# A hybrid decoder layer on eight cores: the down-projection of the 64 sample tokens with its operands exchanged

## The diff under test

For tile 8 the down-projection takes the weights as the stationary operand, 128 x 128 at a time, and moves the 64 tokens: each step of 256 channels becomes two sums of 64 columns instead of one of 256 columns. The sums stand with channels on partitions in a new buffer `dsT` (128 x 16 x 64, float32), to which VectorE adds each group. In the last stage tile 8's part is done first, then tile 0, then sixteen float32 transposes bring `dsT` back to tokens on partitions, and VectorE adds them to `resid` in four pieces. Norm and store take the tiles in the order `TF` = (0, 8, 1, ..., 7), so tile 7 ends instead of tile 8.

```diff
--- before.py
+++ after.py
@@ -362,6 +362,7 @@
     w0flat = wblk[1].rearrange("p k n -> p (k n)")
     mkb = [w0flat[:, i * 1024:(i + 1) * 1024].rearrange("p (h m) -> p h m", h=4) for i in range(4)]
     mvb = [w0flat[:, (4 + i) * 1024:(5 + i) * 1024].rearrange("p (mt c) -> p mt c", mt=2) for i in range(4)]
+    dsT = Place(nc, W2_AT, W2_AT + 16384).put("dsT", [128, 16, TS], F32)
     wbo = wblk[2].rearrange("p k n -> p (k n)").rearrange("p (k n) -> p k n", k=4)
     F_END = Place(nc, W_AT, W_AT + 32768)
     F = Place(nc, W_AT, W_AT + 32768)
@@ -454,6 +455,8 @@
 
     PARTS = ((0, 0), (1, 0), (0, 1), (1, 1))
     FB = (10, 10, 8, 8, 8)
+
+    TF = (0, 8, 1, 2, 3, 4, 5, 6, 7)
     FR = (0, 1, 2, 3, 4, 5)
     R6 = (2, 3, 4, 5, 6, 7)
     RD, RS, RV, RL = (0, 1), (2, 3), (4, 5), (6, 7)
@@ -975,12 +978,31 @@
                 for i in range(9):
                     rows = trows(i)
                     b = pe_bank(ALL, ('fd', m, i), ('dve.x3', m, i))
+                    if i == 8:
+                        for c in range(2):
+                            mm = pe_acc(bank(b)[:, c * TS:(c + 1) * TS], ks(wdm[:, :, c * 128:(c + 1) * 128]),
+                                        ks(aT[:, 0:nf, HALF:TALL]), nf)
+                        mm.then_inc(*sig('pe.fd', m, i))
+                        continue
                     pe_acc(bank(b)[0:rows, 0:256], ks(aT[:, 0:nf, i * 128:i * 128 + rows]), ks(wdm),
                            nf).then_inc(*sig('pe.fd', m, i))
                 m += 1
         pe.wait_ge(*at('wl2', 7))
-        for i in range(9):
-            rows = trows(i)
+        for q in range(2):
+            b = pe_bank(ALL, ('fl', 8, q), ('dve.x4', 8, q))
+            for c in range(4):
+                mm = pe_acc(bank(b)[:, c * TS:(c + 1) * TS], ks(wdl[:, 2 + 2 * q + c // 2, :, c % 2 * 128:c % 2 * 128 + 128]),
+                            ks(aT[:, 0:8, HALF:TALL]), 8)
+            mm.then_inc(*sig('pe.fl', 8, q))
+        for i in range(8):
+            rows = 128
+            if i == 1:
+                pe.wait_ge(*at('dve.x4', 8, 1))
+                for j in range(4):
+                    b = pe_bank(ALL, ('ft', j), ('dve.x5', j))
+                    for c in range(4):
+                        mm = pe.transpose(bank(b)[0:TS, c * 128:(c + 1) * 128], dsT[:, 4 * j + c, :], identf)
+                    mm.then_inc(*sig('pe.ft', j))
             for q in range(2):
                 b = pe_bank(ALL, ('fl', i, q), ('dve.x4', i, q))
                 for k in range(8):
@@ -1375,16 +1397,16 @@
                 n += 1
 
     def act_final():
-        for t in range(9):
+        for p, t in enumerate(TF):
             rows = trows(t)
-            act.wait_ge(*at('dve.x4', t, 1))
-            if t >= 4:
-                act.wait_ge(*at('dve.yt', t - 4))
+            act.wait_ge(*(at('dve.x5', 3) if t == 8 else at('dve.x4', t, 1)))
+            if p >= 4:
+                act.wait_ge(*at('dve.yt', p - 4))
             act.activation(out=jk[0:rows], in_=resid[0:rows, t, :], func=AF.Square,
-                           accum_out=nst[0:rows, t % 4:t % 4 + 1]).then_inc(*sig('act.step'))
+                           accum_out=nst[0:rows, p % 4:p % 4 + 1]).then_inc(*sig('act.step'))
             act.wait_ge(*last('act'))
-            act.activation(out=nst[0:rows, 4 + t % 4:5 + t % 4], in_=nst[0:rows, t % 4:t % 4 + 1], func=AF.Sqrt, scale=1.0 / D,
-                           bias=eps_t[0:rows]).then_inc(*sig('act.std', 'fin', t))
+            act.activation(out=nst[0:rows, 4 + p % 4:5 + p % 4], in_=nst[0:rows, p % 4:p % 4 + 1], func=AF.Sqrt, scale=1.0 / D,
+                           bias=eps_t[0:rows]).then_inc(*sig('act.std', 'fin', p))
 
     def act_program():
         act_front()
@@ -1409,7 +1431,7 @@
         dve.tensor_tensor(out=out, in0=in0, in1=in1, op=op).then_inc(*sig(*(mark or ('dve.step',))))
 
     def dve_rstd(tag, t):
-        rows = NORM[tag][t][0] if tag != 'fin' else trows(t)
+        rows = NORM[tag][t][0] if tag != 'fin' else trows(TF[t])
         s4 = t % 4
         dve.wait_ge(*at('act.std', tag, t))
         dve.reciprocal(out=nst[0:rows, 8 + s4:9 + s4], in_=nst[0:rows, 4 + s4:5 + s4]).then_inc(*sig('dve.rstd', tag, t))
@@ -1881,26 +1903,47 @@
                     rows = trows(i)
                     r2 = resid[0:rows, i, cb * 256:(cb + 1) * 256]
                     dve.wait_ge(*at('pe.fd', m, i))
+                    if i == 8:
+                        d2 = dsT[:, 2 * cb:2 * cb + 2, :].rearrange("p c t -> p (c t)")
+                        if fb == 0:
+                            dve.tensor_copy(out=d2, in_=bank(B.of[('fd', m, i)])[:, 0:2 * TS]).then_inc(*sig('dve.x3', m, i))
+                        else:
+                            tt(d2, d2, bank(B.of[('fd', m, i)])[:, 0:2 * TS], ALU.add, 'dve.x3', m, i)
+                        continue
                     tt(r2, r2, bank(B.of[('fd', m, i)])[0:rows, 0:256], ALU.add, 'dve.x3', m, i)
                 m += 1
 
     def dve_final():
-        for t in range(10):
-            if t < 9:
+        def add(t):
+            for q in range(2):
+                r2 = resid[0:128, t, 1024 + q * 512:1536 + q * 512]
+                dve.wait_ge(*at('pe.fl', t, q))
+                tt(r2, r2, bank(B.of[('fl', t, q)]), ALU.add, 'dve.x4', t, q)
+
+        for q in range(2):
+            d2 = dsT[:, 8 + 4 * q:12 + 4 * q, :].rearrange("p c t -> p (c t)")
+            dve.wait_ge(*at('pe.fl', 8, q))
+            tt(d2, d2, bank(B.of[('fl', 8, q)])[:, 0:4 * TS], ALU.add, 'dve.x4', 8, q)
+        for p in range(10):
+            if p < 9:
+                t = TF[p]
+                if t == 8:
+                    for j in range(4):
+                        r2 = resid[0:TS, 8, j * 512:(j + 1) * 512]
+                        dve.wait_ge(*at('pe.ft', j))
+                        tt(r2, r2, bank(B.of[('ft', j)])[0:TS], ALU.add, 'dve.x5', j)
+                else:
+                    add(t)
+            if p == 1:
+                dve.wait_ge(*at('nfb'))
+            if p >= 1:
+                t = TF[p - 1]
                 rows = trows(t)
-                for q in range(2):
-                    r2 = resid[0:rows, t, 1024 + q * 512:1536 + q * 512]
-                    dve.wait_ge(*at('pe.fl', t, q))
-                    tt(r2, r2, bank(B.of[('fl', t, q)])[0:rows], ALU.add, 'dve.x4', t, q)
-            if t == 1:
-                dve.wait_ge(*at('nfb'))
-            if t >= 1:
-                rows = trows(t - 1)
-                r = resid[0:rows, t - 1, :]
-                dve_rstd('fin', t - 1)
+                r = resid[0:rows, t, :]
+                dve_rstd('fin', p - 1)
                 vchain()
-                dve.scalar_tensor_tensor(out=r, in0=r, scalar=nst[0:rows, 8 + (t - 1) % 4:9 + (t - 1) % 4], in1=nfb[0:rows],
-                                         op0=ALU.mult, op1=ALU.mult).then_inc(*sig('dve.yt', t - 1))
+                dve.scalar_tensor_tensor(out=r, in0=r, scalar=nst[0:rows, 8 + (p - 1) % 4:9 + (p - 1) % 4], in1=nfb[0:rows],
+                                         op0=ALU.mult, op1=ALU.mult).then_inc(*sig('dve.yt', p - 1))
 
     def dve_program():
         dve_front()
@@ -2184,9 +2227,9 @@
                 sp.dma_start(out=(o_mv if isv else o_mk)[mt * 128:(mt + 1) * 128, :], in_=mkvf[mt]).then_inc(*sig('mko%d' % mt, 2 * isv + mt, by=16))
         sp.wait_ge(*at('pe.ffn', 'fu', 21, 1, 2))
         sp.dma_start(out=nfb, in_=nfin.partition_broadcast(128)).then_inc(*sig('nfb', by=16))
-        for t in range(9):
+        for p, t in enumerate(TF):
             rows = trows(t)
-            sp.wait_ge(*at('dve.yt', t))
+            sp.wait_ge(*at('dve.yt', p))
             sp.dma_start(out=y[t * 128:(t + 1) * 128, :] if t < 8 else ys, in_=resid[0:rows, t, :]).then_inc(*sig('yo', t, by=16))
         for name in ('scv', 'ocv', 'kvout', 'kvold', 'ossm', 'hs0', 'hs1', 'hs2', 'hs3', 'mko0', 'mko1', 'yo'):
             sp.wait_ge(*E.total(name))
```

## The program it belongs to

```
def rmsnorm(x, w):
    xf = x.astype(jnp.float32)
    y = xf * lax.rsqrt(jnp.mean(xf * xf, axis=-1, keepdims=True) + EPS)
    return (y * w.astype(jnp.float32)).astype(x.dtype)

def ffn(h, lp):
    return (jax.nn.silu(h @ lp['w_gate']) * (h @ lp['w_up'])) @ lp['w_down']

# in layer(), for the prompts and for the samples alike
x = x + ffn(rmsnorm(x, lp['norm_ffn']), lp)
# at the end, D_MODEL = 2048, D_FF = 5632
y_prompt = rmsnorm(xp, norm_final)
y_sample = rmsnorm(xs, norm_final)
```

## Where the time went without the edit

| | |
|---|---|
| time, three runs | 2096.56, 2293.64, 2309.94 us (median 2293.64) |
| profiled execution: its time, its span | 2097.88 us, 2096.8 us (slowest core) |
| TensorE busy | 1808.1 us (86%) |
| VectorE busy, ScalarE busy | 830.0 us (40%), 612.3 us (29%) |
| chain that ended last: TensorE, DMA, VectorE | 66%, 9%, 8% |
| `ps<-wd,aT` matmuls 128x256 | 2736, 306.7 us busy |
| granted TensorE clock in the down-projections from 1439 us to 2053 us | 1.00 |
| sixteen 64x64 float32 turns at L824 | first starts 730.6 us, last 732.1 us |
| last stage (2053 to 2097 us): TensorE, VectorE busy | 31.18 us, 33.49 us |

### One profiled run, no edit

One profiled execution on the slowest core, in us unless ns is written; L12 is line 12 of the kernel. 1 busy time (PEld: TensorE's weight loads), 2 busy tenths in 40 slices (PEclk: granted clock), 3 DMA queues, 4 the chain that ended last, 5 costly groups with the idle time before them and its releaser, 6 DMA issues.

```text
span 2096.8 us, 33149 instructions; the slowest of 8 cores (2070.2 to 2096.8 us)
## 1 busy us (share of the span) xinstructions
PE 1808.1 (86%) x12380; PEld 1008.8 (48%) x12380; DVE 830.0 (40%) x1481; ACT 612.3 (29%) x918; POOL 319.0 (15%) x538
## 2 busy tenths in 40 slices
PE   2588898889874399895599999999999989999997
PEld 1244453434430144452344486446844764585464
DVE  1466765877756512507511132112301321141127
ACT  3798553555552200722910000000000000000004
POOL 0100113433320000022111001110201022011100
PEclk9799999999895599997899999999999999999999
DMA  9361255000068276559243336441643264145434
GB/s 236 71 141 48 47 82 89 1 1 1 1 99 270 74 150 124 124 86 151 42 70 60 56 51 106 74 73 26 92 80 61 38 105 68 34 62 103 79 81 170
DMA packets 72554, 174.41 MB, mean 83 GB/s; under 512 B 10544, under 2 KB 19504, under 8 KB 68784
## 3 DMA queue, kind: packets, MB, share of 16 engines
q0 software_dynamic: 55616, 111.24, 33.8%
q1 hardware_dynamic: 15776, 60.40, 8.8%
q10 hardware_dynamic: 1008, 0.67, 0.1%
HBM read 264.10 MB, written 21.42 MB: 136 GB/s over the span
## 4 chain that ended last, share of the span: by engine, by line
PE 66%; DMA 9%; DVE 8%; ACT 8%; issue 7%; POOL 1%; DVEq 0%; ACTq 0%; SPq 0%; POOLq 0%
PE ps L471 54%; DMA wu<-w_up 3%; PE ps L616 3%; ACT xn L1012 2%; PE ps L628 2%; DMA h0f<-sssm 2%; DVE cacc L1479 2%; PE ps L987 1%; DMA xine<-xpv 1%; PE ps L643 1%; DMA s_ssm<-h0f 1%; ACT L1015 1%; DMA wblk<-cmk 1%; ACT cacc L1043 1%; DVE rden L1825 1%
## 5 line engine op out<-in xcount | busy, mean ns | idle before, releaser
L471 PE MATMUL ps<-mixT,wg 128*128 128x512 bf16 (+1 forms) x2112 | 351.5, 320 | 14.1 <-DMA wu<-w_up 12.6
L471 PE MATMUL ps<-mixT,wu 128*128 128x512 bf16 (+1 forms) x2112 | 346.0, 317 | 0.0
L1372 ACT ACTIVATE sg<-ps 128x512 f32<-128x512 f32 x132 | 62.4, 473 | 894.7 <-PE ps L471 891.0
L471 PE MATMUL ps<-wd,aT 128*128 128x256 bf16 (+1 forms) x2736 | 306.7, 273 | 4.3 <-DVE aT L1409 3.7
L1409 DVE TENSOR_TENSOR aT<-sg,ps 128x512 bf16<-128x512 f32 x132 | 70.0, 532 | 584.2 <-PE ps L471 583.7
L471 PEld LDWEIGHTS ps<-wd,aT 128*128 128x128 bf16 (+1 forms) x2736 | 265.8, 99 | 44.5 <-issue 17.8
L471 PEld LDWEIGHTS ps<-mixT,wg 128*128 128x128 bf16 x2112 | 162.6, 99 | 185.7 <-issue 23.1
L1409 DVE TENSOR_TENSOR resid<-resid,ps 128x256 f32<-128x256 f32 (+1 forms) x378 | 170.1, 457 | 197.9 <-PE ps L471 193.3
L471 PEld LDWEIGHTS ps<-mixT,wu 128*128 128x128 bf16 x2112 | 161.3, 98 | 166.1
L471 PE MATMUL ps<-wblk,mixT 128*128 128x512 bf16 (+1 forms) x576 | 128.4, 384 | 1.1 <-ACT mixT L1221 1.1
L1479 DVE SCALAR_TENSOR_TENSOR cacc<-cbuf,cw,cacc 128x512 f32<-128x512 f32 x132 | 99.1, 751 | 74.1 <-ACT cacc L1043 64.3
(11 more groups left out here) (294 smaller groups left out, 2021.8 us busy)
## 6 DMA issues: line engine op xcount, KB each, us to landing
wg<-w_gate POOLq DMA_DIRECT2D x88, 256.0 KB, 7.9
wu<-w_up POOLq DMA_DIRECT2D x88, 256.0 KB, 11.4
wd<-w_down POOLq DMA_DIRECT2D x50, 320.0 KB, 5.5
xin<-xo SPq DMA_DIRECT2D x8, 1024.0 KB, 6.1
wblk<-w_out POOLq DMA_DIRECT2D x16, 512.0 KB, 15.3
h0f<-sssm SPq DMA_DIRECT2D x16, 512.0 KB, 6.5
s_ssm<-h0f SPq DMA_DIRECT2D x16, 512.0 KB, 4.6
xin<-xo SPq DMA_DIRECT2D x32, 256.0 KB, 9.2
```

Source lines behind the costliest of these rows:

```text
L471: i = pe.matmul(out, lhsT=lhs[k], rhs=rhs[k], start=(k == 0), stop=(k == n - 1))
L1372: act.activation(out=sg[k % 2][:, 0:gsz], in_=bank(B.of[('fg', n, c2, gi)])[:, 0:gsz], func=AF.Silu).then_inc(*sig('act.sg', n, c2, gi))
```

## On the chip

New time over old: 0.9928, so faster.

| | before | after |
|---|---|---|
| time, undisturbed runs | 2096.56, 2093.55 us | 2078.76, 2081.24, 2077.91, 2076.85 us (median 2078.34) |
| span of the profiled execution (slowest core) | 2096.8 us | 2077.5 us |
| TensorE busy | 1808.1 us | 1785.8 us |
| TensorE's waits for `w_up`, slowest core | 12.6 us | 20.0 us |

The ratio after to before is 0.9928, with a 95% interval from 0.9913 to 0.9944: about 15 us less (the two runs before in the table lie 16.7 us above the changed kernel, the eight undisturbed ones of the experiments 14.3 us). Runs in which a die ran at a lower clock are left out, as the forecast of 2083 us was made against the undisturbed 2097 us and not against the median of 2293.64 us.

A forecast was written before the change was run, and what follows sets the result against it. TensorE was taken to pace the down-projection, VectorE to bound the last stage. 24.6 - 5.5 (borders) - 2 (step weights) - 3 (last stage) = 14 us off 2097 us: 2083 us predicted, between 2073 and 2094 us.

The forecast's parts named there:

- its mechanism: Down-projection, paced by TensorE: sixteen 64-column matmuls replace tile 8's eight of 256 columns; part of the saving becomes border waiting.
- two large terms: Down-projection steps save 24.6 us in all; 5.5 us of that becomes longer waiting at four group borders.
- The lower clock behind the borders: Gate matmuls behind the four group borders: the forecast counted waits only and had no term for the clock.
- the last stage: Last stage: VectorE bounds (33.49 us busy, TensorE 31.18 us); additions, turns and a full-tile last store take off 3 us.
- the waits for the steps' own weights: Down-projection steps: each step's weights have a shorter time to land; 2 us taken off the saving.
- TensorE's time in 36 steps: Down-projection: 0.63 us saved per step of eight blocks, about 0.75 us per step of ten, 24.6 us in all.
- the borders between groups: Four group borders: what the last two steps save becomes longer waiting for gate and up weights, 5.5 us.
- sixteen turns: Last stage: at twice the 0.1 us of a 64-wide turn, 3.2 us of TensorE, partly hidden.
- a larger last store: End of the last stage: the last store is a full tile, counted within the 3 us taken off.

## Afterwards

### Why the prediction was right in its mechanism and its two large terms, and off in three small ones

The forecast was 14 us off the undisturbed 2097 us, to 2083 us; the kernel took 2078.34 us, and the ratio to before, 0.9928, makes about 15 us. The mechanism and the two large terms hold; the steps that failed are three small terms. The lower clock behind the borders was put at nothing and cost 1.2 us more than before, the last stage was put at 3 us and grew by 1.5 us for another reason than the one given, and the waits for the steps' own weights were put at 2 us and grew by about 0.5 us.

**What the change gains: TensorE's time in 36 steps.** The down-projection is paced by TensorE. The 64-token tile cost 1.10 us in a step of eight blocks, more than a tile of 128 tokens (0.87 us), because it sent the same 256 columns of weights through, and sent them through a stationary operand only 64 wide. In the new form sixteen matmuls of 64 columns take 0.47 us. The forecast was 0.63 us for a step of eight and 0.75 us for one of ten, 24.6 us in all. By the distance between the starts of undisturbed steps they fell from 8.08 to 7.45 us and from 10.05 to 9.32 us, that is by 0.63 and 0.73 us. Over 16 steps of ten and 20 of eight this makes 24.3 us, the main cause of the shorter time.

**What the 0.63 us consists of.** With tile 8's stationary operand padded to 128 columns, and all else as before, the tile took 0.87 us, and the kernel 0.9971 of the time before. So 0.23 us, more than a third, belongs to the 64-wide stationary operand, and the other 0.40 us to the columns that no longer move. The prediction had the sum right from the distance between VectorE's additions, and did not take it apart.

The trace of the kernel before shows where in the step the 0.23 us lies. TensorE's weight loads (engine PEld), which run beside the matmuls, pause in front of the 64-wide tile and again behind it:

```profile
1687.96 0.10 PEld L471 LDWEIGHTS ps<-wd,aT 128*128 128x128 bf16 x1
1688.26 0.79 PEld L471 LDWEIGHTS ps<-wd,aT 128*64 128x64 bf16 x8 [0.21 <-issue]
1689.26 1.75 PEld L471 LDWEIGHTS ps<-wd,aT 128*128 128x128 bf16 x17 [0.20 <-issue]
```

At each of these two places the next matmul starts 0.20 us after the one before it (0.203 us at all 272 changes to 64 columns on the eight cores). Within the tile matmuls follow each other every 0.11 us, as in a full tile. So the cost is that of two changes of the operand's width in a step, and not of eight slower matmuls. The padded run bears this out: it has no such change, and its steps of eight and of ten blocks both became 0.22 us shorter.

The Trainium skill, "TensorE: Matmul & The Clock Gate", section "Weight-path perf modes — Fast Weight Load (FWL) and DoubleRow", states that the faster weight load is used when the number of weights is 128 and the type is not float32. The trace agrees as far as the loads go, 0.11 us each for 64 columns and 0.10 us for 128, but the matmuls kept their pace behind either, so slower loads alone do not make the 0.23 us. Whether the pause comes from the change between the two kinds of load, no run shows.

**What does not reach the end: the borders between groups.** The first gate and up weights of the next group are issued when the sixth of eight steps ends, and TensorE waits for them. Whatever the last two steps save is waited out. The forecast took 5.5 us off for this; the waits for `w_up` grew in the mean from 12.7 to 18.6 us on the four cores that wait longer (one of each neighbouring pair), and from 3.5 to 8.8 us on the other four, that is by 5.9 and 5.3 us. Further runs show that the landing of the weights is the cause. With the last two steps of each group done in the old way the kernel took 2077.35 us, no more than the changed kernel. With these weights issued from the third step on, the waits were gone, and the new form then was 21.2 us faster than the old (2052.02 against 2073.24 us), where with the weights issued as before it was about 15 us.

**The clock after the borders, left out of the sum.** A wait can cost more than itself. In the table by stretch (length, TensorE busy and matmuls, granted clock, DMA share, GB/s) the first gate matmuls behind a border before the change, after waits of 1.67 and 4.99 us:

```profile
1521.60:1525.30 3.70, 3.68 (x18) 1.00 1.05 164
1710.40:1716.70 6.30, 6.21 (x17) 0.57 1.12 209
```

and after the change, at the first of these two borders, now behind a wait of 4.83 us:

```profile
1507.00:1513.50 6.50, 6.46 (x17) 0.56 1.08 182
1513.50:1518.00 4.50, 4.50 (x22) 1.00 0.76 142
```

After the short wait the clock stayed at 1.00, 2.4 GHz; after the longer ones most of the sixteen matmuls ran at the lower level, 1.2 GHz, and took 2.6 and 2.8 us more (6.21 and 6.43 us busy against 3.61 us). On the slowest core three borders were so slowed or partly so before and four after. By the lengths of the gate and up stages the lower clock cost 1.2 us more in the mean of the cores that wait longer and 1.9 us more on the others. These means are from one execution of each kernel, in which single cores lie further apart than that (on the cores that wait longer 4.8 to 7.1 us before and 5.1 to 8.7 us after). Nor does the cost follow the length of the wait: behind waits of 2.68 and 5.09 us on the slowest cores the sixteen matmuls took 1.7 and 1.6 us more. The Trainium skill, "TensorE: Matmul & The Clock Gate", section "What's actually happening", states that the lower rate is the default and that activity releases it; the trace agrees, with 1.00 again from 1513.50 us on. The prediction counted the waits and not this.

**The last stage, forecast too dear.** The forecast held that VectorE bounds the last stage, and took 3 us off for more additions on it, sixteen turns and a larger last store. Measured from the end of the last group's fourth step, it is 45.5 us instead of 44.0 us. TensorE's timeline after shows the turns:

```profile
2037.35 1.91 PE L1004 MATMUL ps<-cst,dsT 128*64 128x128 f32 x16
2039.10 1.24 PE L1009 MATMUL ps<-wdl,aT 128*128 128x512 bf16 x5
```

They hold TensorE for 1.75 us, 0.11 us each, where the estimate doubled the price of a 64-wide turn to 0.2 us. And VectorE's four additions of tile 8 were free:

```profile
2037.62 3.07 DVE L1431 TENSOR_TENSOR resid<-resid,ps 128x512 f32<-128x512 f32 x5 [1.04 <-PE ps L1009]
2042.17 0.16 DVE L1437 RECIPROCAL nst<-nst 128x1 f32<-128x1 f32 x1 [1.48 <-ACT nst L1408]
2042.44 2.35 DVE L1945 SCALAR_TENSOR_TENSOR resid<-resid,nst,nfb 128x2048 f32<-128x2048 f32 x1
```

After the five additions (four of them tile 8's) VectorE still waits 1.48 us for ScalarE's first square root. From the first matmul of tile 0 to the end of VectorE's last multiplication it is 39.7 us, as before (2033.9 to 2073.6 us, and 2052.8 to 2092.5 us). So neither the turns nor the additions lengthened this path. What the stage grew by is the 1.9 us in which tile 8's last sums run ahead of tile 0, which the forecast did not name, less 0.4 us at the last store, which it had counted as a cost.

**The steps' own weights, forecast at 2 us.** By the starts of the steps, those that took longer than an undisturbed one add up to 0.6 us before and 1.1 us after, in the mean of the cores that wait longer, probably for these weights. That is 0.5 us more where the forecast had 2 us; shorter steps left their loads nearly enough time.

**The sum.** On the cores that wait longer: 24.3 us less in the steps, 5.9 us more waiting at the borders, 1.2 us for the clock, 1.5 us in the last stage, 0.5 us within the steps. That leaves 15.2 us; from the first gate matmul to the end these cores took 14.8 us less in the mean (1041.4 to 1026.6 us), so 0.4 us stays without a name. The runs with the weights issued earlier check the borders' part. Without the waits the change took 22.2 us off the same stretch, so 7.4 us were lost at the borders, where waits and clock together make 7.1 us. The forecast's 14 us came out as close as it did partly by luck, because its errors had opposite signs: the last stage and the step weights were each about 1.5 us too dear, the clock was missing with 1.2 us, and the border waits and the steps were 0.4 and 0.3 us too favourable.

### What to carry to other kernels

In this kernel a tile with few rows is better as the moving operand than as the stationary one: as stationary operand it pays for all columns of the other side and, here, 0.23 us per step for the two changes to 64 columns and back. Padding it to 128 columns saves only the second part. Before counting a saving per step, look at which steps are followed by a load issued at a fixed point: there the saving becomes a wait, and a wait may lower the clock behind it, so moving the load's issue (here 19 us for the kernel before with nothing else changed) can be worth more than the faster step.

### What the runs showed of the hardware that was not expected

The eight cores run the same program, yet one core of each neighbouring pair (0 and 1, 2 and 3, 4 and 5, 6 and 7) has a span some 16 to 21 us shorter than the other in the executions of the table, and which one it is changes from run to run. Waits for `w_up`, by core:

| kernel | 0 | 1 | 2 | 3 | 4 | 5 | 6 | 7 |
|---|---|---|---|---|---|---|---|---|
| before | 3.3 | 12.6 | 16.5 | 3.1 | 4.0 | 11.1 | 3.6 | 10.6 |
| after | 20.0 | 9.8 | 9.0 | 19.5 | 17.9 | 7.6 | 8.8 | 16.8 |
| last two steps old | 13.7 | 3.7 | 12.8 | 3.7 | 13.4 | 3.5 | 13.7 | 3.7 |

In each of these twelve pairs the core that begins the feed-forward block later is the one that waits more (before, cores 0 and 1 begin at 1052.2 and 1055.7 us, each counted from its own first instruction). With the weights issued earlier there were no such waits: in the old form the eight cores' spans lay within 6 us of each other (2065.2 to 2070.8 us), in the new form within 12 us, and from the first gate matmul to the end within 2 us in both. Whether the two cores of a pair hinder each other's loads was not tested, as no run here had one core of a pair idle; the cause stays open.
